# Placing VectorE's two-operand work ahead of GpSimd's sample state, with sums over all 64 columns

### What is the reference?

```python
def wkv7_scan(s0, r, w, k, v, a, b):
    def step(s, inp):
        r_t, w_t, k_t, v_t, a_t, b_t = inp
        sa = jnp.einsum('nhvk,nhk->nhv', s, a_t)
        s = s * w_t[:, :, None, :] + sa[..., None] * b_t[:, :, None, :] + v_t[..., None] * k_t[:, :, None, :]
        return s, jnp.einsum('nhvk,nhk->nhv', s, r_t)
...
    y, wkv_new = wkv7_scan(wkv0.astype(f32), rf, decay.reshape(rh), kmod, vf, -kk, kk * a.reshape(rh))
...
    bonus = jnp.sum(rf * kmod * lp['rwkv_r_k'], axis=-1, keepdims=True) * vf
    y_rwkv = ((y + bonus.reshape(n, t, RWKV_W)) * g).astype(h.dtype)
...
    mix = jnp.concatenate([o_att.reshape(n, t, ATT_W), y_rwkv, y_conv.astype(h.dtype)], axis=-1) @ lp['w_out']
```

### What does the change do?

VectorE's keys, grown keys, last token differences, reads and bonus move from among the Gram matrices and levels to the end of `dve_gates`; its splits move ahead of the levels, and GpSimd's first product waits for them. The two half additions of GpSimd go, and VectorE sums 64 columns where it summed 32; GpSimd multiplies `S1` by `key(1)` first and forms the second products from that. ScalarE's exponentials and key terms move ahead of gates 12 to 17, and `aT` and `gr` lie in the ring of `wL`. TensorE's gates use three banks in turn, and the sample vectors are transposed between gates 16 and 17. During the input projection the convolution taps are spread between tails of weight chunks (`between`), and the value loads are spread over steps. The diff, cut to its core:

```diff
-    aT = at("aT", [P, RT, N], F32, M0 + 27456)
+    aT = at("aT", [P, RT, N], F32, 32768 + G)
-    gr = at("gr", [P, RT, N], F32, M0 + 10560)
+    gr = at("gr", [P, RT, N], F32, 32768)
...
     def act_split_conv(act):
-        act.wait_ge(S("decayed"), 3)
+        act.wait_ge(S("conv_made"), 1)
...
     def dve_split_conv(dve):
-        dve.wait_ge(S("grams_made"), 6)
+        dve.wait_ge(S("head_spread"), 1)
...
     def pool_rwkv(pool):
...
+        pool_state_rows(pool)
         pool.wait_ge(S("vectors_back"), 16)
         pool.wait_ge(S("state_in"), 16)
         pool.wait_ge(S("tables_in"), 32)
-        pool.wait_ge(S("decayed"), 3)
+        pool.wait_ge(S("grams_made"), 6)
+        pool.wait_ge(S("attention_split"), 2)
+        pool.wait_ge(S("conv_split"), 1)
...
-        def halve():
-
-            w = C // 2
-            g.tensor_tensor(S2[:, :, 0:w], S2[:, :, 0:w], S2[:, :, w:2 * w], ALU.add).then_inc(S("sample_parts"), 1)
-        step(g.tensor_tensor(S2[:], S1[:], key(0), ALU.mult))
-        halve()
-        pool_state_rows(pool)
+        g.tensor_tensor(S2[:], S1[:], key(0), ALU.mult).then_inc(S("sample_parts"), 1)
         g.tensor_tensor(ycat[:], sv[:, 2:4, :], sv[:, 4:5, :].broadcast_to([96, 2, C]), ALU.mult
                         ).then_inc(S("sample_parts"), 1)
-        step(g.tensor_tensor(sv[:, 0, :], sv[:, 1, :], sv[:, 4, :], ALU.mult))
+        pool.wait_ge(S("sample_parts"), 1)
+        step(g.tensor_tensor(S1[:], S1[:], key(1), ALU.mult))
         pool.wait_ge(S("sample_sums"), 1)
-        step(g.tensor_tensor(S2[:], S1[:], key(0), ALU.mult))
-        halve()
-        step(g.tensor_tensor(S1[:], S1[:], key(1), ALU.mult))
+        g.tensor_tensor(S2[:], S1[:], key(4), ALU.mult).then_inc(S("sample_parts"), 1)
         pool.wait_ge(S("sample_sums"), 3)
...
     def act_gates(act):
         ex = nc.scalar.activation
         act_gate(act, (10, 11))
-        act_sample_values(act, 2)
-        act.wait_ge(S("tables_in"), 32)
-        for m in Zq:
-            identity(m)
-        act_keep_picked(act)
-        act_shift(act)
-        act_gate(act, range(12, 18))
         act.wait_ge(S("decay_logs"), 7)
         ex(aT[:, :, 0:T], aT[:, :, 0:T], ACT.Exp, scale=-DECAY).then_inc(S("decays"), 1)
         ex(gr[:, :, 0:T], lc[:, :, 0:T], ACT.Exp, scale=DECAY).then_inc(S("decays"), 1)
-        act.wait_ge(S("chunk_used"), OUT)
+        act_sample_values(act, 2)
         act.wait_ge(S("gates_out"), 12)
...
+        act_gate(act, (12, 13))
+        act_keep_picked(act)
+        act_shift(act)
+        act_gate(act, (14, 15, 16))
+        act.wait_ge(S("vectors_turned"), 1)
+        ex(sT[:].rearrange("p q c -> p (q c)"), ps[0:96, 5, 0:384], ACT.Copy).then_inc(S("vectors_staged"), 1)
+        act_gate(act, (17,))
+        ex(rd[:, :, 0:T], lc[:, :, 0:T], ACT.Exp, scale=-DECAY).then_inc(S("decays"), 1)
+        act.wait_ge(S("tables_in"), 32)
+        for m in Zq:
+            identity(m)
...
     def dve_gates(dve):
...
+        dve.wait_ge(S("decay_logs"), 6)
+        v.tensor_tensor(aT[:, :, 0:T], lc[:, :, 0:T], sw[:, :, 0:T], ALU.subtract).then_inc(S("decay_logs"), 1)
         dve.wait_ge(S("head_spread"), 1)
...
-        dve.wait_ge(S("decay_logs"), 6)
-        dve.wait_ge(S("values_used"), 3)
-        v.tensor_tensor(aT[:, :, 0:T], lc[:, :, 0:T], sw[:, :, 0:T], ALU.subtract).then_inc(S("decay_logs"), 1)
...
         v.tensor_tensor(bk[:, :, :, C:3 * C], pairs(bT), pairs(gr), ALU.mult).then_inc(S("decayed"), 1)
+        dve_keys(dve)
+        dve_grown_keys(dve)
+        dve_last_tokens(dve)
+        dve_reads(dve)
+        dve_bonus(dve)
+        dve_sample_out(dve)
...
     def dve_inverse(dve):
...
         dve_level(dve, 0)
-        dve_keys(dve)
         dve.wait_ge(S("grams_made"), 2)
         dve_gram(dve, 2, Aq[0], SL, 4)
-        dve_grown_keys(dve)
...
-        dve_last_tokens(dve)
-        dve_reads(dve)
+        dve_split_attention(dve)
+        dve_split_samples(dve)
+        dve_split_conv(dve)
         for lv in range(LEVELS):
             for n in range(2):
                 dve.wait_ge(S("level_z"), 2 * lv + n + 1)
                 dve_level(dve, 2 * (lv + 1) + n)
-            if lv == 0:
-                dve_split_attention(dve)
-                dve_sample_out(dve)
-                dve_split_conv(dve)
-            if lv == 1:
+            if lv == 3:
                 dve.wait_ge(S("sample_parts"), 1)
-                v.tensor_reduce(smal[:, 0:C], S2[:, :, 0:C // 2], AX.X, ALU.add).then_inc(S("sample_sums"), 1)
+                v.tensor_reduce(smal[:, 0:C], S2[:], AX.X, ALU.add).then_inc(S("sample_sums"), 1)
                 dve.wait_ge(S("sample_parts"), 2)
                 v.tensor_reduce(smal[:, C:C + 2], ycat[:], AX.X, ALU.add).then_inc(S("sample_sums"), 1)
-            if lv == 2:
-                dve_bonus(dve)
-                dve_split_samples(dve)
-            if lv == 3:
-                dve.wait_ge(S("sample_parts"), 3)
-                v.tensor_reduce(smy[:], S2[:, :, 0:C // 2], AX.X, ALU.add).then_inc(S("sample_sums"), 1)
...
         solved(0)
         solved(1)
+        dve.wait_ge(S("sample_parts"), 3)
+        v.tensor_reduce(smy[:], S2[:], AX.X, ALU.add).then_inc(S("sample_sums"), 1)
         reads(2)
```

More of the change, by code:

```diff
@@ L512, in act_in @@
             18: [lambda: act_probs(act, 1)],
-            19: [lambda: act_attended(act)],
-            20: [lambda: act_load_values(act, (0, 1, 2))],
-            21: [lambda: act_sample_exp(act)],
+            19: [lambda: act_attended(act), lambda: act_load_values(act, (0,))],
+            20: [lambda: act_load_values(act, (1,))],
+            21: [lambda: act_load_values(act, (2,)), lambda: act_sample_exp(act)],
             22: [lambda: act_bend(act)],
@@ L637, in dve_in @@
             19: [lambda: dve_key_scores(dve, (6, 7)), lambda: dve_conv_in(dve)],
-            20: [lambda: dve_sample_max(dve), lambda: dve_conv_rows(dve), lambda: dve_conv_taps(dve, (2, 1))],
-            21: [lambda: dve_sample_probs(dve), lambda: dve_conv_taps(dve, (0,)), lambda: dve_conv_samples(dve)],
-            22: [lambda: dve_turned_sample_probs(dve), lambda: dve_token_shift(dve, (15, 16, 17))],
+            20: [lambda: dve_sample_max(dve), lambda: dve_conv_rows(dve), lambda: dve_conv_taps(dve, (2,))],
+            21: [lambda: dve_sample_probs(dve)],
+            22: [lambda: dve_turned_sample_probs(dve), lambda: dve_token_shift(dve, (16, 17))],
             23: [lambda: dve_token_shift(dve, (18, 19, 20, 21))],
             24: [lambda: dve_token_shift(dve, (22, 23)), lambda: dve_scan_mask(dve), lambda: dve_key_scale(dve)],
+        }
+        between = {
+            (21, 0): lambda: dve_conv_taps(dve, (1,)),
+            (21, 1): lambda: dve_conv_taps(dve, (0,)),
+            (22, 0): lambda: dve_conv_samples(dve),
+            (22, 1): lambda: dve_token_shift(dve, (15,)),
         }
@@ L646, in dve_in @@
                 tail(dve, CK, IN, IN_PER, i, k)
+                if (i, k) in between:
+                    between[i, k]()
             project(dve, i - 1, 2 * ((i - 1) % 2))
@@ L1195, in act_load_values @@
             act.wait_ge(S("attended"), 1)
+        if seqs[0] == 2:
             act.wait_ge(S("key_scores"), NB)
@@ L1485, in pe_key_sums, with gate_bank @@
         last.then_inc(S("head_sums"), 1)
+    def gate_bank(m):
+        return 2 + m % 3 if m >= 12 else 6 + m % 2
     def pe_gate(pe, ms):
@@ L1494, in pe_gate @@
                 pe.wait_ge(S("sample_columns"), 2)
-            if m == 12:
+            if m in (12, 13):
+                pe.wait_ge(S("kk_made"), 2)
+            elif m == 14:
                 pe.wait_ge(S("state_rows"), 3)
-            elif m == 13:
-                pe.wait_ge(S("values_out"), 5)
+            elif m > 14:
+                pe.wait_ge(S("gates_out"), m - 2)
             elif m >= 2:
@@ L1505, in pe_gate @@
                 a, b = lora[:, 1, cols], pj[:, 31, :]
-            nc.tensor.matmul(ps[:, (4 if m >= 12 else 6) + m % 2, 0:N], a, b, start=True, stop=True
+            nc.tensor.matmul(ps[:, gate_bank(m), 0:N], a, b, start=True, stop=True
                              ).then_inc(S("gates_made"), 1)
@@ L1521, in pe_gates @@
         pe_sample_values(pe, 2)
-        pe_collect_values(pe, 2)
-        pe_shift(pe)
-        pe_gate(pe, range(12, 18))
         pe.wait_ge(S("mixed"), 14)
@@ L1527, in pe_gates @@
         turn_tokens(pe, pvr, 0, 6)
+        pe_gate(pe, (12, 13))
+        pe_collect_values(pe, 2)
+        pe_shift(pe)
+        pe_gate(pe, (14, 15, 16))
+        pe.wait_ge(S("values_out"), 5)
+        pe.wait_ge(S("sample_vectors"), 6)
+        for q in range(3):
+            last = nc.tensor.transpose(ps[0:96, 5, q * P:q * P + P],
+                                       svec[:, 2 * q:2 * q + 2, :].rearrange("p a m -> p (a m)"), ident)
+        last.then_inc(S("vectors_turned"), 1)
+        pe_gate(pe, (17,))
         pe.wait_ge(S("gates_out"), 18)
+        pe.wait_ge(S("vectors_staged"), 1)
```

(9 more changed lines are left out.)

### What did one profiled run look like?

One profiled execution on the slowest core, in us unless ns is written; L12 is line 12 of the kernel. 1 busy time (PEld: TensorE's weight loads), 2 busy tenths in 40 slices (PEclk: granted clock), 3 DMA queues, 4 the chain that ended last, 5 costly groups with the idle time before them and its releaser, 6 DMA issues. The chain is left out here.

```text
span 2185.8 us, 44752 instructions
## 1 busy us (share of the span) xinstructions
PE 2087.0 (95%) x18392; PEld 2050.2 (94%) x18392; DVE 1201.9 (55%) x1203; ACT 880.8 (40%) x1003; POOL 199.2 (9%) x177
## 2 busy tenths in 40 slices
PE   6999999999999999999995679999999999999997
PEld 5999999999999999999874579999999999999997
DVE  5555555555454454769866755555555555544442
ACT  4444444434343443443334334444444444433332
POOL 3000000000000000025204740100000000000000
PEclk9999999999999999999997889999999999999998
DMA  5555555555555566577841035555555555555652
GB/s 159 183 182 181 183 179 180 179 182 182 174 180 184 174 184 193 156 231 210 256 140 38 9 110 178 180 183 179 181 180 182 182 181 176 183 174 184 193 173 94
DMA packets 359421, 373.40 MB, mean 171 GB/s; under 512 B 13417, under 2 KB 351885, under 8 KB 359238
## 3 DMA queue, kind: packets, MB, share of 16 engines
q1 hardware_dynamic: 349280, 348.17, 51.0%
q0 software_dynamic: 6320, 17.55, 3.2%
q10 hardware_dynamic: 3742, 6.52, 1.0%
HBM read 366.89 MB, written 5.32 MB: 170 GB/s over the span
## 5 line engine op out<-in xcount | busy, mean ns | idle before, releaser
L311 DVE TENSOR_TENSOR wL<-raw,wH 128x1024 fp32r<-128x1024 f32 (+1 forms) x676 | 829.1, 1232 | 858.1 <-ACT wH L305 857.8
L305 ACT ACTIVATE wH<-raw 128x1024 fp32r<-128x1024 f32 (+1 forms) x676 | 699.6, 1038 | 992.9 <-PE ps L326 922.0
L324 PE MATMUL ps<-xH,wH 128*128 128x264 f32 x3616 | 1031.8, 285 | 15.2 <-DVE wL L311 15.1
L326 PE MATMUL ps<-xH,wL 128*128 128x264 f32 x3616 | 1029.2, 285 | 0.0
L325 PE MATMUL ps<-xL,wH 128*128 128x264 f32 x3616 | 1029.1, 285 | 0.0
L324 PEld LDWEIGHTS ps<-xH,wH 128*128 128x128 f32 x3616 | 683.3, 189 | 19.6 <-issue 18.9
L326 PEld LDWEIGHTS ps<-xH,wL 128*128 128x128 f32 x3616 | 683.1, 189 | 0.0
L325 PEld LDWEIGHTS ps<-xL,wH 128*128 128x128 f32 x3616 | 682.5, 189 | 0.2
L324 PE MATMUL ps<-hH,wH 128*128 128x264 f32 x1408 | 402.4, 286 | 0.0
L326 PE MATMUL ps<-hH,wL 128*128 128x264 f32 x1408 | 401.4, 285 | 0.0
L325 PE MATMUL ps<-hL,wH 128*128 128x264 f32 x1408 | 401.3, 285 | 0.0
(11 more groups left out here) (367 smaller groups left out, 1131.9 us busy)
## 6 DMA issues: line engine op xcount, KB each, us to landing
raw<-in_ffn_w_gate_dram SPq DMA_DIRECT2D x176, 512.0 KB, 3.5
raw<-in_ffn_w_up_dram SPq DMA_DIRECT2D x176, 512.0 KB, 3.5
raw<-in_ffn_w_down_dram SPq DMA_DIRECT2D x128, 512.0 KB, 3.6
raw<-in_w_in_dram SPq DMA_DIRECT2D x100, 512.0 KB, 4.8
raw<-in_ffn_w_down_dram SPq DMA_DIRECT2D x64, 384.0 KB, 3.0
raw<-in_w_out_dram SPq DMA_DIRECT2D x32, 512.0 KB, 4.3
kb<-in_cache_swa_k_dram POOLq DMA_DIRECT2D x24, 256.0 KB, 6.6
vb<-in_cache_swa_v_dram ACTq DMA_DIRECT2D x24, 256.0 KB, 5.8
```

Of the source, the lines that this page charges most:

```text
L305: nc.scalar.activation(wH[:, k % RING, 0:nk, :], raw[:, k % RING, 0:nk, :], ACT.Copy).then_inc(S("head_made"), 1)
L311: nc.vector.tensor_tensor(wL[:, k % RING, 0:nk, :], raw[:, k % RING, 0:nk, :], wH[:, k % RING, 0:nk, :].bitcast(F32), ALU.subtract).then_i ...
L324: nc.tensor.matmul(out, wH[:, k % RING, q, cols], high, start=a, stop=False)
L326: last = nc.tensor.matmul(out, wL[:, k % RING, q, cols], high, start=False, stop=b)
```

### What were the times without the change?

| what | value |
| --- | --- |
| time, median of 3 runs | 2186.36 us (2181.76 to 2187.85) |
| the profiled execution | 2187.53 us, span 2185.8 us |
| TensorE / VectorE / ScalarE / GpSimd busy | 95% / 55% / 40% / 9% |
| 1150 to 1250 us: TensorE / VectorE / GpSimd busy | 59.03 / 71.78 / 58.32 us |
| 1150 to 1250 us: granted TensorE clock | 0.76 |
| chain of waits: first Gram matrix on TensorE | 1175.01 us, 1.53 us |
| chain of waits: last split of the RWKV rows (L2069) | 1298.75 us, 1.01 us |

### What happened to the run time?

The edit saved 1.7% of the run time.

The kernel after takes 2148.39 us (median of 4 runs, 2147.82 to 2149.76); the kernel before, beside it on the same chip, 2187.11 us (4 runs). The ratio is 0.9828, with a 95% interval of 0.9811 to 0.9846: 38.7 us less, or 1.7%. The profiled execution's span is 2146.1 us, against 2185.8.

What follows compares the result with a forecast made beforehand. In the changed stage three engines wait for one another, the path mostly through VectorE. 27.5 us of standing still plus 5 make 32.5 less; after 3.4 and 1 to 2 given back, about 28 net: 2159 us, 2149 to 2172.

Steps and rivals of the forecast that it cites:

- VectorE stands still for 9 us at the differences and for 18.5 at the bonus: VectorE's SBUF work beside GpSimd's products: about 9 us lost at the differences, 18.5 at the bonus, all in the chain.
- The moved work, some 10 us long by itself, fits largely into the gap ahead of the Gram matrices: VectorE's work put ahead of GpSimd's first product: an estimated 10 us, largely fitting where VectorE waited for the Gram matrices.
- 3.4 us given back, as the splits hold up the first level: VectorE's splits, which GpSimd's first product now waits for: some 3.4 us that hold up the first level.
- About 5 us from decay exponentials that no longer stand behind six gates: Decay exponentials and key terms leave their place behind six gates, 4.83 us in the chain; first Gram matrix about 5 earlier.
- 1 to 2 us given back at the second sum, over 64 columns: VectorE's second 64-column sum, about 4.6 us against 2.30 for a half sum, ahead of the third read; 1 to 2 count.
- 2 us allowed for GpSimd's later end, beside the sum and not in it: GpSimd's chain, tied to later sums, may end close to the output projection's need of its buffers; 2 us allowed.

### Why the prediction had the side and the cause right and the size too small

The main cause of the gain is that VectorE's work with inputs from SBUF no longer stands still beside GpSimd's large products. Before, the two differences of the last tokens took 10.02 us and the six bonus products 20.96; after, 0.84 and 2.52. With GpSimd's large products cut to 2 of 64 rows or left out, and VectorE's order left as it was, the kernel took 2157.5 us in place of 2186.83. With the bonus alone put back beside GpSimd in the kernel after, it took 2161.9 in place of 2148.39.

The forecast was 2159 us, about 28 less, in a range from 2149 to 2172; measured were 2148.39, 38.7 less and 0.6 us below that range. Step by step:

- **VectorE stands still for 9 us at the differences and for 18.5 at the bonus: held, within 1 us.** The bonus stood between levels 2 and 3 of the inverse, whose five levels TensorE, ScalarE and VectorE work out in turn, and from one to the other the path is 17.7 us shorter after the change. The stretch with the differences, from VectorE's first copy of a Gram matrix to that of level 0, is 12.8 us shorter; 9.2 of it are their own shortening, 10.02 less 0.84.
- **The moved work, some 10 us long by itself, fits largely into the gap ahead of the Gram matrices: the step that was mis-sized.** The sum counted only the standing still, and so not that the keys, grown keys and reads leave the path as well. The rest of the 12.8 us, 3.6, comes from there: with small products and the order of before, where nothing stands still, the same stretch took 14.15 us, against 9.45 after. The gap was not quite free either: of the moved work the product for the reads took 3.27 us in place of 1.76, beside a product of 12x768 on GpSimd of 1.80 us. With the half additions put back it was a copy of 128x24 that was caught there, with 1.60 us in place of 0.18.
- **3.4 us given back, as the splits hold up the first level: failed.** The splits, now ahead of the levels, ended at 1178.15 us, and the copy of level 0 behind them still waited 0.20 us for TensorE.
- **About 5 us from decay exponentials that no longer stand behind six gates: held, but not by itself.** The first Gram matrix starts at 1165.52 us, not 1175.01, 6.4 earlier as counted from the decay scans, and from the scans to VectorE's first copy behind it is 4.7 us less. With the exponentials put behind the gates again the stretch took 38.7 us, in place of 29.2 after and 33.9 before: their place is worth 9.5 us, about half of which pays for the work moved there.
- **1 to 2 us given back at the second sum, over 64 columns: failed.** It takes 4.40 us, but from the end of the levels to the last RWKV split it is 57.29 us after and 57.30 before.
- **2 us allowed for GpSimd's later end, beside the sum and not in it: held.** From the last split to the first product of the output projection it is 3.40 us in place of 1.22. GpSimd still forms its last slice there, and the first tail of a weight chunk stands beside its 2.34 us addition: three tails took 5.68 us, where two had taken 2.36.
- **TensorE's clock: not in the prediction.** From 1220 to 1240 us, with TensorE waiting for the bonus, the granted clock before was 0.57 of full on average, mostly the lower level of 1.2 GHz. In the window 1180 to 1200 after, with the levels following each other, it was 1.00, which is 2.4 GHz. Before, TensorE's first transposes behind the differences and behind the bonus took 1.54 us each time, and 0.87 in a later level. The levels from 0 to 2, and the last, took 1.8 and 1.1 us less after the change.
- **3.1 us ahead of the stage: not in the prediction, and open.** The scans started earlier in the profile after. With the input projection's steps as before the kernel took 2150.74 us, ratio 0.9836 (0.982 to 0.9852), which is not told apart from the change's 0.9828 (0.9811 to 0.9846). In three profiles with the old steps the scans started at 1140.81 to 1142.79 us, in four with the new ones at 1137.24 to 1139.69, so the steps are the likely source.

The forecast's own terms make 27.6 us, and the span is 39.7 shorter. The 12.1 between them are 3.8 at the stretch with the differences, 3.4 and 1.5 that were not given back, 2.9 in the levels and 3.1 ahead of the stage, less 2.2 at the output projection; what remains is below 1 us each. The other half of the change, VectorE's sums over all 64 columns, has no part in the gain: with GpSimd's half additions put back the kernel took 2144.78 us, ratio 0.9813 (0.9796 to 0.9829).

How the bonus stood still is in these rows of the kernel before: GpSimd's timeline, VectorE's first bonus product, and all six of them with shortest, median and longest in ns.

```profile
1210.77 8.92 POOL L1446 TENSOR_TENSOR S<-S,sv 96x4096 f32<-96x4096 f32 x1 [7.81 <-DVE smal L2163]
1219.77 4.52 POOL L1438 TENSOR_TENSOR S<-S 96x2048 f32<-96x2048 f32 x1
1224.26 8.99 POOL L1448 TENSOR_TENSOR S<-S,sv 96x4096 f32<-96x4096 f32 x1
```

```profile
1213.79 6.19 DVE L1704 SCALAR_TENSOR_TENSOR pj<-pj,vcol 128x264 f32<-128x264 f32 x1
```

```profile
L1704 DVE SCALAR_TENSOR_TENSOR pj<-pj,vcol x6: 479/2579/9027, 1213.8 to 1234.3; 128x264 f32<-128x264 f32 x6
```

The first bonus product ran from 1213.79 to 1219.98 us, GpSimd's product beside it from 1210.77 to 1219.69, and the longest bonus product took 9.03 us, as long as GpSimd's 8.99. The Trainium skill, page "SBUF — State Buffer", section "Who interferes with whom", says that an instruction of VectorE with two SBUF inputs contends with one of GpSimd that reads SBUF, that the ports they share are an exclusive lock, and that the order of issue decides which of the two is blocked. The traces agree: GpSimd's product had begun 3.02 us ahead of the first bonus product, and this one ended 0.29 us behind it.

### What carries over to other kernels?

When an instruction of VectorE takes many times what the same size takes elsewhere, lay GpSimd's timeline beside it: here one with 0.48 us of work was shown as 9.03 us busy. Such work is worth moving ahead of GpSimd's long instructions, or into the gaps between them, where it costs what its size says or nothing; look for GpSimd's short instructions in the gap too, as the one of 1.80 us here cost 1.5. Copies and products with an operand in PSUM can stay: VectorE's masked copy of 128x768 out of PSUM took 1.05 us beside GpSimd's 8.94 us product and 1.03 without it. Before taking work from the engine that is off the path, see whether it would otherwise only wait: with GpSimd's 9.1 us of half additions put back the kernel took 2144.78 us, no more than the 2148.39 without them.

### What did the runs show of the hardware?

The standing still is given as busy time: VectorE shows 18.87 of 20 us busy from 1220 to 1240 before. Of these 14.7 are the end of the bonus, all of which took 2.52 us after the change.

An instruction with one SBUF input can be caught too: the `TENSOR_SCALAR` over 128x2 took 4.41 us beside GpSimd's 4.78 us half addition, 0.18 with small products, and a `COPY` of 128x24 took 1.60 beside GpSimd's product of 12x768, and 0.18 clear of it. Not every one is: in the kernel after, a `RECIPROCAL` of 12x136 began 0.06 us behind a 2.34 us addition of GpSimd and took 0.98 us, as it did before, when GpSimd had ended.

A wait of VectorE also costs behind its end: after the 16.5 us of the bonus put back, TensorE's first transposes took 1.54 us in place of 0.87. And GpSimd can be the one that waits: its product of 96x128 took 1.26 us in the kernel with small products, where a product of VectorE with two SBUF inputs had begun 0.87 us earlier, and 0.46 in the kernel after.
